# Expert overflow slots in a mixture-of-experts layer: one multiplication pass over eight k-slabs instead of two over four

## What was changed

In each gate-and-up block the extras of k-slabs 0 to 3, which stood behind the fourth slab, are moved behind the eighth, so that all eight slabs' extras are multiplied in one go. Slab and matmul counts stay as they are. `act_turned` of the block before stays behind the fourth slab of the second and third block, now directly behind that slab's main matmuls. The waits for the extras' inputs of the first block of the first expert go, and the third block's wait for a free PSUM bank moves along.

```diff
                         last.then_inc(moe_mm, 1)
-                        if k == 3:
-                            if e == 0 and b == 0:
-                                pe.wait_ge(xg_act, 5)
-                                pe.wait_ge(xg_dve, 5)
+                        if k == DC - 1:
                             if b == 2:
                                 pe.wait_ge(gu_ok, GU0 + 3 * e + 1)
-                            extras_of(e, b, range(4))
-                        if k == DC - 1:
-                            extras_of(e, b, range(4, DC))
+                            extras_of(e, b, range(DC))
```

## What the kernel has to compute

```python
def _swiglu(h, wg, wu, wd):
    return (jax.nn.silu(h @ wg) * (h @ wu)) @ wd

def _moe(h, router_w, router_b, wg, wu, wd):
    logits = (h @ router_w).astype(jnp.float32) + router_b.astype(jnp.float32)
    probs = jax.nn.softmax(logits, axis=-1)
    top_p, top_i = lax.top_k(probs, TOP_K)
    top_p = top_p / jnp.sum(top_p, axis=-1, keepdims=True)
    gates = jnp.sum(jax.nn.one_hot(top_i, N_EXPERTS, dtype=jnp.float32) * top_p[..., None], axis=-2)
    y = jnp.zeros(h.shape, jnp.float32)
    for e in range(N_EXPERTS):
        y = y + gates[..., e:e + 1] * _swiglu(h, wg[e], wu[e], wd[e]).astype(jnp.float32)
    return y.astype(h.dtype)
```

## The kernel as it stood

| what | before |
|---|---|
| median time of 3 runs | 1601.41 us (1599.55 to 1601.67) |
| time of the profiled execution | 1602.27 us |
| its span | 1600.5 us |
| TensorE matmul busy | 1556.1 us (97%) |
| TensorE weight load busy | 1385.3 us (87%) |
| VectorE busy | 935.9 us (58%) |
| ScalarE busy | 740.9 us (46%) |
| granted TensorE clock, mean | 0.991 |

### Its profile

The page is one execution under the profiler, slowest core; times in us unless marked ns, Lnnn a source line. Parts: engine busy times, 40 slices in busy tenths (PEclk is TensorE's granted clock), DMA queues, the critical chain, the costliest instruction groups (busy, mean ns, idle before and its releaser), DMA issues.

```text
span 1600.5 us, 29886 instructions
## 1 busy us (share of the span) xinstructions
PE 1556.1 (97%) x12340; PEld 1385.3 (87%) x12340; DVE 935.9 (58%) x1278; ACT 740.9 (46%) x1135; POOL 269.1 (17%) x342
## 2 busy tenths in 40 slices
PE   8999999999999999999999979999999999999988
PEld 7999998999999999898999967777777777777988
DVE  4577635443244434565677266767777677776464
ACT  5232544222122323443325357656666566666362
POOL 6655401000000000305561013000000000003010
PEclk9999999999999999999999989999999999999999
DMA  6465552223222332324663426888677877779312
GB/s 198 110 144 142 162 166 67 92 97 104 77 92 91 99 101 66 111 67 107 139 168 86 144 79 249 307 289 298 245 279 281 292 288 262 271 278 345 117 55 93
DMA packets 78237, 266.39 MB, mean 166 GB/s; under 512 B 10833, under 2 KB 11353, under 8 KB 78097
## 3 DMA queue, kind: packets, MB, share of 16 engines
q1 hardware_dynamic: 63072, 219.51, 41.3%
q0 software_dynamic: 15040, 45.13, 8.9%
HBM read 243.48 MB, written 21.35 MB: 165 GB/s over the span
## 4 chain that ended last, share of the span: by engine, by line
PE 84%; issue 6%; DVE 5%; ACT 2%; POOL 1%; DMA 1%; ACTq 0%; POOLq 0%; DVEq 0%; SPq 0%
PE lin L809 68%; PE aux L809 13%; DVE zreg L2066 1%; DVE zreg L2069 1%; PE aux L1268 1%; DVE h_lo L2069 1%; ACT h_hi L1502 1%; DVE x L2066 1%; PE aux L1157 1%; DMA wreg<-in_w_in_slabs 1%; PE aux L1159 0%; DVE wlo L2066 0%; POOL x L613 0%; DVE y_lo L2066 0%; PE aux L1204 0%
## 5 line engine op out<-in xcount | busy, mean ns | idle before, releaser
L809 PE MATMUL lin<-h_hi,whi 128*128 128x260 f32 x1616 | 427.7, 286 | 10.7 <-DVE zreg L2066 7.4
L809 PE MATMUL lin<-h_lo,whi 128*128 128x260 f32 x1616 | 420.8, 282 | 0.0
L809 PE MATMUL lin<-h_hi,wlo 128*128 128x260 f32 x1616 | 325.6, 283 | 0.0
L809 PEld LDWEIGHTS lin<-h_hi,whi 128*128 128x128 f32 x1616 | 305.1, 189 | 15.3 <-DVE wlo L2066 10.4
L809 PEld LDWEIGHTS lin<-h_lo,whi 128*128 128x128 f32 x1616 | 304.8, 189 | 0.5 <-issue 0.5
L2066 DVE TENSOR_TENSOR dw<-wreg,dw 128x1024 fp32r<-128x1024 f32 (+1 forms) x184 | 214.9, 1177 | 85.5 <-ACT dw L1502 81.7
L809 PEld LDWEIGHTS lin<-h_hi,wlo 128*128 128x128 f32 x1616 | 248.7, 189 | 0.0
L1502 ACT ACTIVATE dw<-wreg 128x1024 fp32r<-128x1024 f32 (+1 forms) x184 | 186.6, 1022 | 113.3 <-PE lin L809 106.3
L2066 DVE TENSOR_TENSOR wlo<-wreg,whi 128x1024 fp32r<-128x1024 f32 (+1 forms) x140 | 185.7, 1328 | 72.4 <-ACT whi L1502 71.4
L809 PE MATMUL lin<-dw,xg_hi 128*128 128x512 f32 (+1 forms) x768 | 208.7, 381 | 2.5 <-DVE xg_lo L2069 2.5
L1502 ACT ACTIVATE whi<-wreg 128x1024 fp32r<-128x1024 f32 (+1 forms) x140 | 151.5, 1085 | 86.2 <-DMA wreg<-in_w_in_slabs 32.6
(11 more groups left out here) (374 smaller groups left out, 2536.6 us busy)
## 6 DMA issues: line engine op xcount, KB each, us to landing
wreg<-in_moe_gate_up_wide SPq DMA_DIRECT2D x96, 512.0 KB, 5.3
wreg<-in_moe_w_down SPq DMA_DIRECT2D x56, 512.0 KB, 5.3
wreg<-in_w_in_slabs SPq DMA_DIRECT2D x44, 512.0 KB, 3.7
ring_more<-in_moe_gate_up_wide SPq DMA_DIRECT2D x32, 512.0 KB, 5.3
wreg<-in_moe_gate_up_rest SPq DMA_DIRECT2D x32, 384.0 KB, 5.8
ring_more<-in_moe_gate_up_rest SPq DMA_DIRECT2D x32, 384.0 KB, 5.2
wreg<-in_ffn_w_gate SPq DMA_DIRECT2D x22, 512.0 KB, 3.5
wreg<-in_ffn_w_up SPq DMA_DIRECT2D x22, 512.0 KB, 3.5
```

Of the source, the lines that this page charges most:

```text
L809: return nc.tensor.matmul(out, lhsT, rhs, start=start, stop=stop)
```

## Timing with the edit

Change in run time: +0.49%.

The kernel after takes 1609.42 us (median of 7 runs, 1606.07 to 1611.97) against 1601.67 us before (7 runs, 1599.55 to 1603.45): a ratio of 1.0049, with a 95% interval of 1.0038 to 1.0060. It is slower, by 7.75 us, or half a percent.

What follows compares the result with a forecast made beforehand. The prediction took TensorE to bound the expert stage. Waits for VectorE cost 10.4 us against 5.3 saved by fewer switches, plus 5.1 us: 1606.3 us, between 1602.6 and 1610.5.

Steps and rivals of the forecast that it cites:

- The direction and the range: Whole kernel: slower, 1606.3 us, between 1602.6 and 1610.5; chances 0.73 slower, 0.16 the same, 0.11 faster.
- TensorE is the bound, so a stall shows in the end: Expert stage: TensorE's matmuls fill every stretch between 1005 and 1420 us, so shortening or stalling its stream shows in the end.
- The waits, put at 1.3 us an expert: Second and third block: TensorE waits some 0.6 and 0.7 us for VectorE's product; 10.4 us over eight experts.
- The saved switches, put at 0.66 us an expert: Each of 24 blocks: one switch between main matmuls and extras fewer, 0.22 us each, 5.3 us in all.
- The net in a middle expert, put at +0.64 us: Waits against saved switches: 10.4 us lost against 5.3 saved over eight experts, plus 5.1 us.
- Few waits for transfers, and so nothing in the sum: Ring places come free eight at a time, yet few transfer waits expected; no size given, could add more.
- Two waits for VectorE in each expert, and no others: Only the product for the extras, in the second and third block, makes TensorE wait: 1.3 us an expert.
- The strongest way to the other side: Longer pause at block's end gives vector engines a head start, only saved switches stay: 1596 us; chance of faster 0.11.

## Looking back

### Why the prediction was right, and which terms were too small

The change makes the kernel slower, 1609.42 us against 1601.67, mainly because TensorE now waits for VectorE in the second and third block of each expert, twice 0.6 to 0.7 us, where half of the extras used to fill that time: 8 x 1.39 = 11.1 us. The saved switches, the passages of TensorE between main matmuls and extras, pay back 8 x 0.88 = 7.0. A further 3.9 us come from the first and the last expert, from late weight transfers and from more such waits for VectorE.

- *The direction and the range.* The forecast was slower, 1606.3 us, between 1602.6 and 1610.5. Both hold. That it came within 3.1 us is in part luck: the switches, taken too small by 1.7 us, make up for part of what was left out.
- *TensorE is the bound, so a stall shows in the end.* Right. The kernel before with the transposes put ahead of the extras, which adds the wait with the extras still in two groups, took 1612.72 us against 1601.26, and a middle expert 68.58 us in place of 67.04.
- *The waits, put at 1.3 us an expert.* Measured 1.39: a middle expert takes 67.55 us after the change, and 66.16 with the transposes one slab later, where VectorE's product is there in time.
- *The saved switches, put at 0.66 us an expert.* Measured 0.88, 67.04 - 66.16, with the transposes one slab later. The forecast took 0.22 us a switch, half of it read from the extras' own stretch. In the first block the eight slabs' extras gain 0.14 us (3.60 in place of 3.74), but the whole block 0.35 (14.72 in place of 15.07): the main matmuls beside the extras gain more than was put in for them.
- *The net in a middle expert, put at +0.64 us.* Measured +0.51 (67.55 - 67.04), 4.1 us over eight experts against the 5.1 forecast.
- *Few waits for transfers, and so nothing in the sum.* This term was mis-sized. In a middle expert it holds: with the first and the last expert left as before, the kernel took 1604.09 us, 2.8 over before, close to six times 0.51. In those two it fails: of the 7.75 us lost, 7.75 - 2.83 - 2 x 0.51 = 3.9 lie there beyond the net of a middle expert. ScalarE waited 8.4 us for slabs in all, where the list of the kernel before has none. By the trace late transfers hold TensorE for 2.6 us at most: the first expert's second block takes 1.5 us longer than a middle expert's, and in the last expert a wait of 1.05 us ends behind a split that a transfer held. The traces suggest why: slabs of 512 KB landed 9.1 us after issue in the first expert against 4.9 in a middle one, while GpSimd's transfers moved 4.92 MB in the same 35 us. No run took these transfers out, so this reason is argued. The forecast named the term as what could add more.
- *Two waits for VectorE in each expert, and no others.* The last expert has more. There TensorE also transposes rows that VectorE weights and adds for the final sum, and the extras covered that work too: in that expert's third block VectorE ends it 4.18 us after the transposes before it in the old kernel and 4.19 in the new, but TensorE, without the extras in between, now waits 0.95 us, and 0.33 in a second place. With the turned products one slab later two such waits, 1.02 and 0.95 us, are still there. The sum had nothing for them.
- *The strongest way to the other side*, that the longer pause at a block's end lets VectorE start the next block ahead. It didn't: in the second block VectorE's product ended 1122.66 - 1116.53 = 6.13 us after the block's first main matmul before and 1123.11 - 1116.99 = 6.12 us after. The splits in between wait for TensorE's slabs of the same block, so no pause ahead of the block moves them.

With the first and last expert as before and the transposes one slab later between, the kernel takes 1594.76 us against 1599.92: the gain from fewer switches is real, 5.2 us in six experts. The change as made lost it twice over, 11.1 + 3.9 us against 7.0.

### What to carry to other kernels

Work that moves out of a gap uncovers what the gap hid: look up which wait ends behind the moved work, and when its releaser finishes, counted from the start of the same block. When the releaser hangs on the same block's first steps, moving the consumer one step later helps where a head start can't (here 1.39 us an expert). Do this for every stretch in which the work stood: the last expert had waits that a middle one has not. Buffers that come free in larger groups need a check in the stretch with the heaviest other traffic, not in the average one.

### What was not expected

- In the profile of after, the first and the last expert were the only places where ScalarE waited for transfers, and the DMA view of the first showed its later landings before the change already: in the trace of before the slabs of 384 KB landed after 9.0 us there, against 5.1 in a middle one.
- In the last expert the granted TensorE clock fell in two of the six profiles, behind 20 matmuls of one column each (1.85 us), which stand in all six. In the profile of before the slab and the extras that follow (1443.39 to 1448.43 us) ran at a granted clock of 0.66, in part at the lower of the two levels, 1.2 GHz in place of 2.4, and four slabs' extras took 3.13 us in place of 1.93. In after (1446.79 to 1451.90) it stayed at 1.00. The arrangement of that expert doesn't settle it: with first and last expert as before, the clock fell with the transposes behind the fourth slab in the middle experts (2.86 us) and not with them behind the fifth (1.93). The last expert with all behind it took 165.27 us in the profile of before, with the dip, and 1591.9 - 1428.19 = 163.7 in that last one, without it, so the table of stretches shows the last expert's loss some 1.6 us too small: about 2.8 us, an estimate from these two profiles. Why the clock falls in one execution and not in another is open.
